# One list of steps for both layers of a streaming encoder, in place of two programs with a fence between them

## The chip, the cores and the metric

The kernel runs on the 8 cores of one Trainium2 chip. Each core takes one of the 8 prompt streams and one of the 8 sample streams, with its own copy of the weights, and no core waits for another. The metric is the device time in microseconds (us) of the slowest core. On each core five engines take their instructions in the order in which they are written: TensorE (PE in the rows, its weight loads PEld), VectorE (DVE), ScalarE (ACT), GpSimd (POOL) and SyncE (SP), which here only starts DMAs. Engines wait for one another by semaphores that the code counts by hand.

## The reference

Two layers over a prompt of 4096 frames and a sample of 32 frames, both 1024 wide, per stream:

```python
# layer 0, prompt; the sample runs the same with 15 + 512 rows of history
h = rmsnorm(x, norm_pre[0])
u, q, k, v, g_pool, g_att = split(h @ w_in_even)              # 6 x 512 columns
pool_out = multi_scale_pool(u)          # trailing means 2/4/8/16, minus token, 128x128 maps
att = band_attention(q, k, v, rel_bias) # 8 heads, own chunk of 64 and the 8 before
mixed = concat([pool_out * silu(g_pool), att * silu(g_att)])
x1 = x + rmsnorm(mixed @ w_out_even, norm_post[0])
# layer 1
h = rmsnorm(x1, norm_pre[1])
q, k, v, o, z, gates = split(h @ w_in_odd)                    # 5 x 1024 + 8 columns
# mLSTM, chunk by chunk: hc_t from C, n, m; then C, n, m advance (4 heads of 256)
out = layernorm(hc) * gain * sigmoid(o) * silu(z)
y = x1 + rmsnorm(out @ w_out_odd, norm_post[1])
```

The outputs are y for prompt and sample, and the last keys, values, pooling rows and mLSTM states of both.

## The kernel before, in words

Each engine's program is written from a list of steps. `l0_order` makes the list of layer 0, `l1_order` that of layer 1, and each engine walks the list and issues what the step means for it. So the list sets the order on all engines at once. The four PSUM banks of `pD` are handed out in a ring (`Banks`). The two layers are two separate blocks. At the end of a block each engine waits until every semaphore has its last value (`fence`), and layer 1 has its own SBUF and PSUM buffers, laid out over those of layer 0.

**Layer 0** works on 8 tiles of 512 frames, in rounds. Round r holds the attention of tile r: 20 groups in the later rounds, each a step `qk` (scores, L693), an exponential on ScalarE (L851), a product with a bias table on VectorE (L1075) and `pv` (L707). Between the groups stand "dense" items, 8 matmuls of 512 columns each: for tile r the gates `ga` (L638), for tile r-1 the output projection `out` (L645), for tile r+1 the projections V, k, u, q, gp (L630, L638). In round 7 there is no next tile. Its dense items are spread over the first 8 groups (`spread`), 12 groups follow without any, and then come the last tile's 8 `out` items. After them `sample_order` appends the whole layer 0 of the sample: its loads (`s_x`), projections (L630, L638), attention (L750, L760) and output.

The transposes of `h`, `att`, `ktok` and `outm` are DMAs that SP starts. A tile's `out` items wait for the transposes of its four `att` blocks (L1242).

**Layer 1** works on chunks, the sample first (`CHUNKS = ["s"] + list(range(NCH))`) and then 32 chunks of 128 prompt frames. Its `pool1` starts the weight loads from the float32 inputs, which the DMA casts to bf16 (L1850, L1851), and VectorE then multiplies each by its gain (`ws`, L1663). A chunk has the projections k, v, o, z (L1449), q (L1428) and `out` (L1459, for the chunk two before), 64 matmuls of 128 columns for q and 8 x 10 of 512 for the others; between them stand scores (L1481), the readout (L1491, L1496) and 8 state updates (L1504, L1807). Once in four chunks `gate` (L1439) starts a chain g1, g2, gT, g4 for the next four. A chunk's input takes a load (`ld`), a sum of squares on ScalarE (`sq`, L1549), two steps on GpSimd (L1860, L1862), a scaled copy on ScalarE (`h`, L1557) and a transposing DMA (L1914).

Of the kernel before, what the change touches and what calls it, by code (L numbers as in the profile page):

```python
# [21 lines left out]
class Sig:  # L22

    def __init__(self, nc, stack, name, marks, by=1):
# [5 lines left out]
        self.layer = 0  # L33

    def flat(self, key):
        out = (self.layer, self.name)
        for k in key:
            out += k if isinstance(k, tuple) else (k,)
        return out

    def tick(self, *key):
        self.n += self.by
        self.marks[self.flat(key)] = self.n
        return self.sem, self.by

    def at(self, *key):
        if "second" not in self.marks:
            return self.sem, 1
        return self.sem, self.marks[self.flat(key)]

    def now(self):

        return self.sem, self.n

# [14 lines left out]
class Banks:  # L69


    def __init__(self, marks, ring, layer=0):
        self.marks = marks
        self.layer = layer
# [6 lines left out]
    def fill(self, key, *areas):  # L81
        self.before[key] = [self.held[a] for a in areas if a in self.held]
# [4 lines left out]
    def ring(self, key):  # L87
        self.fill(key, self.n % self.size)
        self.n += 1

    def emptied(self, key, sig, *event):
        self.marks.setdefault(("emptied", self.layer, key), {})[sig.name] = event

    def free(self, key, sigs):
        out = []
        for k in self.before[key]:
            for name, event in self.marks.get(("emptied", self.layer, k), {}).items():
                out.append(sigs[name].at(*event))
        return out
# [11 lines left out]
    "g_set", "g_rs", "g_sum", "g_u", "g_res", "g_prs", "g_ln", "g_zero",  # L111
)
LOADS = (
    "d_const", "d_x0", "d_x1", "d_xq0", "d_xq1", "d_y0", "d_y1", "d_o0", "d_o1", "d_bias", "d_mask", "d_small", "d_wmix",
    "d_wV", "d_wk", "d_wu", "d_wq", "d_wgp", "d_wga", "d_wout", "d_ck", "d_cv", "d_x1s",
    "d_hT0", "d_hT1", "d_aT0", "d_aT1", "d_kT0", "d_kT1", "d_oT0", "d_oT1",
    "d_c1", "d_x10", "d_x11", "d_ctr0", "d_ctr1", "d_n", "d_w1g", "d_w1k", "d_w1o", "d_w1z", "d_w1v", "d_w1q", "d_w1out",
)
W0_COL = {"u": 0, "q": 512, "k": 1024, "V": 1536, "gp": 2048, "ga": 2560}

# [13 lines left out]
def l0_order(banks):  # L134

    order = []
    later = []

    def step(*s):
        order.append(s)  # L140
# [4 lines left out]
    def passed():  # L145
        for x in later:
            x[0] -= 1
        for x in [x for x in later if x[0] <= 0]:
            later.remove(x)
            order.append(x[1])  # L150
# [1904 lines left out]
```

## Time and profile before

| | |
|---|---|
| time, median of 3 runs | 1776.9 us (1775.41 lowest) |
| the profiled execution: time | 1771.94 us |
| the profiled execution: span of its slowest core, core 1 | 1770.4 us |
| spans of all 8 cores | 1747.0 to 1770.4 us |
| TensorE busy | 1469.7 us (83%) |
| VectorE, ScalarE, GpSimd busy | 941.0, 829.1, 261.1 us |
| DMA, mean | 97 GB/s |

The span runs from a core's first to its last instruction, 1.5 us less than the execution's own time. All times of trace rows count from the span's start. "Busy" sums an engine's instructions; it says nothing of which engine the others waited for.

### The profile page before, as it was taken

How to read it: one execution, taken by the hardware profiler on the slowest of the kernel's cores; microseconds unless marked ns; L12 is line 12 of the kernel's file. 1: busy time of each engine (PE TensorE's matmuls, PEld its weight loads, DVE VectorE, ACT ScalarE, POOL GpSimd, SP SyncE). 2: the span in 40 equal slices, each digit the busy share in tenths (PEclk: the TensorE clock that was granted, in tenths of full speed). 3: DMA queues.
4: the chain of work that ended last, by engine and by line, in shares of the span. 5: the costliest groups of instructions: out<-in, count | busy, mean ns of one | idle time of the engine just before them, and what ended most of it. 6: DMA issues, size and time to landing. Idle time of an engine off the chain costs nothing.

```text
span 1770.4 us, 32497 instructions; the slowest of 8 cores (1747.0 to 1770.4 us)
## 1 busy us (share of the span) xinstructions
PE 1469.7 (83%) x10167; PEld 778.0 (44%) x10167; DVE 941.0 (53%) x2178; ACT 829.1 (47%) x1405; POOL 261.1 (15%) x499
## 2 busy tenths in 40 slices
PE   4789999988999974500488999999999999999994
PEld 2334444443444432200244556555555655555551
DVE  2546465555555553200355666666666666666663
ACT  3446656555565441211134555555555555554441
POOL 2321312212121202020001111111111111110010
PEclk9899999999999976655699999999999999999997
DMA  9826152542525035199413234343423333432223
GB/s 190 139 66 146 49 153 54 126 110 72 138 67 161 20 105 126 36 151 189 105 38 83 74 90 108 79 102 90 108 73 102 96 87 95 88 84 63 64 60 91
DMA packets 207497, 171.75 MB, mean 97 GB/s; under 512 B 162365, under 2 KB 173909, under 8 KB 207330
## 3 DMA queue, kind: packets, MB, share of 16 engines
q1 hardware_dynamic: 186898, 147.50, 32.0%
q0 software_dynamic: 20432, 22.17, 8.8%
q8 instruction: 87, 1.43, 0.3%
q14 instruction: 80, 0.66, 0.1%
HBM read 116.06 MB, written 38.21 MB: 87 GB/s over the span
## 4 chain that ended last, share of the span: by engine, by line
PE 41%; DVE 4%; DMA 3%; issue 3%; ACT 3%; SPq 2%; POOL 1%; DVEq 0%; ACTq 0%; POOLq 0%
PE pD L1449 24%; PE pD L1428 6%; PE pD L1459 5%; DMA xr<-x1d 2%; PE pU L1504 2%; PE pR L1491 2%; SPq L1914 1%; PE pD L1439 1%; PE pD L1481 1%; PE pR L1496 1%; DVE W L1663 1%; ACT Cb L1606 1%; DVE AC L1681 1%; SPq L1934 1%; ACT L1587 1%
## 5 line engine op out<-in xcount | busy, mean ns | idle before, releaser
L1449 PE MATMUL pD<-W,hT 128*128 128x512 bf16 (+1 forms) x2112 | 501.7, 389 | 14.4 <-DVE W L1663 14.2
L1449 PEld LDWEIGHTS pD<-W,hT 128*128 128x128 bf16 (+1 forms) x2112 | 207.7, 100 | 247.2 <-issue 38.1
L630 PE MATMUL pD<-hT,W 128*128 128x512 bf16 x1024 | 253.8, 402 | 12.2 <-DVE W L1019 12.2
L851 ACT ACTIVATE ex<-pS 128x1024 bf16<-128x1024 f32 (+3 forms) x156 | 154.3, 989 | 67.8 <-PE pS L693 65.3
L1075 DVE TENSOR_TENSOR ex<-ex,E 128x512 bf16<-128x512 bf16 (+2 forms) x156 | 74.8, 480 | 208.4 <-ACT ex L851 207.8
L630 PEld LDWEIGHTS pD<-hT,W 128*128 128x128 bf16 x1024 | 100.3, 102 | 144.2 <-issue 48.9
L638 PE MATMUL pD<-W,hT 128*128 128x512 bf16 x544 | 133.5, 393 | 10.7 <-DMA hT<-h 5.9
L1807 DVE SCALAR_TENSOR_TENSOR Cf<-Cf,gsb,pU 128x257 f32<-128x257 f32 x264 | 115.6, 478 | 44.6 <-PE pU L1504 43.2
L1459 PE MATMUL pD<-W,outT 128*128 128x512 bf16 (+1 forms) x528 | 129.9, 390 | 10.9 <-DMA outT<-outm 6.1
L645 PE MATMUL pD<-W,mixedT 128*128 128x512 bf16 (+1 forms) x528 | 126.2, 390 | 9.9 <-DMA mixedT<-att 9.9
L1428 PE MATMUL pD<-hT,W 128*128 128x128 bf16 (+1 forms) x2112 | 126.7, 218 | 0.0
L1428 PEld LDWEIGHTS pD<-hT,W 128*128 128x128 bf16 x2112 | 121.3, 98 | 2.6 <-issue 0.9
L1868 POOL TENSOR_TENSOR ln<-ln,nhalf 128x2 f32<-128x2 f32 (+1 forms) x66 | 45.9, 695 | 482.6 <-DVE ln L1785 482.6
L1628 ACT ACTIVATE junk<-pD 128x512 bf16<-128x512 f32 (+1 forms) x66 | 39.2, 594 | 149.2 <-PE pD L1459 148.3
L707 PE MATMUL pN<-Vr,ex 128*128 128x65 bf16 x1200 | 65.3, 199 | 32.7 <-DVE att L960 25.4
L707 PEld LDWEIGHTS pN<-Vr,ex 128*128 128x128 bf16 x1200 | 58.5, 101 | 74.8 <-issue 45.1
L1606 ACT ACTIVATE Cb<-Cf,gsb 128x514 bf16<-128x514 f32 x132 | 87.7, 718 | 5.6 <-DVE Cf L1835 5.5
L638 PEld LDWEIGHTS pD<-W,hT 128*128 128x128 bf16 x544 | 50.6, 100 | 76.2 <-issue 26.5
L1459 PEld LDWEIGHTS pD<-W,outT 128*128 128x128 bf16 (+1 forms) x528 | 52.3, 100 | 70.8 <-issue 18.4
L645 PEld LDWEIGHTS pD<-W,mixedT 128*128 128x128 bf16 (+1 forms) x528 | 49.7, 100 | 74.9 <-issue 24.0
L1618 ACT ACTIVATE hc<-pR,ln 128x256 f32<-128x256 f32 (+1 forms) x132 | 67.1, 561 | 32.2 <-DVE ln L1791 32.2
L1736 DVE TENSOR_TENSOR wv<-pD,gsb 128x512 bf16<-128x512 f32 (+1 forms) x66 | 45.7, 692 | 63.3 <-PE pD L1449 63.3
(193 smaller groups left out, 1940.0 us busy)
## 6 DMA issues: line engine op xcount, KB each, us to landing
xr<-xp SPq DMA_DIRECT2D x32, 512.0 KB, 4.6
xq<-xp SPq DMA_DIRECT2D x32, 512.0 KB, 4.2
x1d<-xq SPq DMA_DIRECT2D x32, 512.0 KB, 4.0
xr<-x1d SPq DMA_DIRECT2D x32, 512.0 KB, 4.3
xq<-x1d SPq DMA_DIRECT2D x32, 512.0 KB, 4.6
yp<-xq SPq DMA_DIRECT2D x32, 512.0 KB, 2.7
W<-w1in POOLq DMA_DIRECT2D x5, 2048.0 KB, 51.3
W<-w0in POOLq DMA_DIRECT2D x6, 1024.0 KB, 43.6
```

Of the source, the lines that this page charges most:

```text
L630: i = e.matmul(out=out, lhsT=W0[:, kc, co:co + 128], rhs=rhs[:, kc, :], start=kc == 0, stop=kc == 7)
L638: i = e.matmul(out=bank(key)[0:nt, :], lhsT=lhs[:, kc, :], rhs=W0[:, kc, co:co + 512], start=kc == 0, stop=kc == 7)
L645: i = e.matmul(out=bank(key)[0:nt, :], lhsT=chunk(kc), rhs=W0[:, kc, 3072 + hf * 512:3584 + hf * 512], start=kc == 0, stop=kc == 7)
L707: t = e.matmul(out=pN[:, hh, i * 65:(i + 1) * 65], lhsT=ex[:, b, hh, i * 128:(i + 1) * 128], rhs=Vr[:, blk, 2 * hp + hh, :], start=j == 0 ...
L851: e.activation(out=ex[:, b, :, c0:512], in_=pS[:, :, c0:512], func=AF.Exp, scale=0.125).then_inc(*S["a_exp"].tick(s[1:]))
L1075: e.tensor_tensor(out=x, in0=x, in1=t, op=ALU.mult).then_inc(*S["v_PT"].tick(s[1:]))
L1428: i = e.matmul(out=ring(s)[:, f4 * 128:f4 * 128 + nt], lhsT=W1[:, kc, fc * 128:(fc + 1) * 128], rhs=hT[:, sl6(c), kc, 0:nt], start=kc == 0 ...
L1449: i = e.matmul(out=ring(s)[0:nt, :], lhsT=hT[:, sl6(c), kc, 0:nt], rhs=W1[:, kc, co:co + 512], start=kc == 0, stop=kc == 7)
L1459: i = e.matmul(out=ring(s)[0:nt, :], lhsT=outT[:, kc, 0:nt], rhs=W1[:, kc, co:co + 512], start=kc == 0, stop=kc == 7)
L1606: e.activation(out=Cb[:, sl2(c), hh, :, :], in_=Cf[:, hh, :, :], func=AF.Copy, scale=gsb[:, par(tile_of(c)), k:k + 1]).then_inc(*S["a_C"]. ...
L1618: i = e.activation(out=hc[0:nt, hh * 256:(hh + 1) * 256], in_=pR[0:nt, b, 0:256], func=AF.Identity, scale=ln[0:nt, 3, hh:hh + 1], bias=ln[ ...
L1807: e.scalar_tensor_tensor(out=Cf[:, hh, cc, :], in0=Cf[:, hh, cc, :], scalar=gsb[:, par(tile_of(c)), k:k + 1], in1=pU[:, cc, 0:257], op0=AL ...
```

## The change

- The two blocks and the fence between them become one block. `plan` makes one list for both layers; `l1_order` is a generator that `plan` advances (`next(second)`) at chosen places, so that steps of layer 1 stand between steps of layer 0. Names in PSUM and SBUF are shared: `pS` takes the place of `pR`, `pN` that of `pU`.
- The weights live in slots of one tile `W`; layer 1's k, q, o take over the slots that layer 0's V/k, u/q, gp/ga leave, z those of `hT` and `uT`, v a buffer over layer 0's attention buffers, and `out` the slot of layer 0's `out`.
- During rounds 0 to 5 GpSimd starts 48 DMAs that cast layer 1's weights from the float32 inputs to a bf16 copy in DRAM, `w1b`, in pieces of 128 x 1024 (step `wc`). Six loads of 2 MB without a cast bring them into the slots later (step `wl`).
- The sample's layer 0 moves into round 7, between the attention groups; round 7 has a `spread` of 14. Its attention is done in two score steps and one `pv` step.
- In layer 1 the prompt's chunks come first and the sample last, with its state in a buffer of its own; the sample's state export comes at the very end.

```diff
-CHUNKS = ["s"] + list(range(NCH))
+CHUNKS = list(range(NCH)) + ["s"]
...
+    pieces = [("call", ("wc", kind, kc)) for kind in W1_KINDS for kc in range(8)]
...
+        if r == NMT - 1:
+            items += [("s_cpool",), ("s_feat", "u"), ("call", ("s_pool",))] + outs_of(r - 1, 0) + outs_of(r - 1, 1)
+            items += [("s_feat", "q"), ("s_feat", "k")] + outs_of(r - 1, 2) + outs_of(r - 1, 3) + [("s_feat", "gp"), ("second",), ("second",)]
+            items += [("s_tok", kind) for kind in ("ga", "ut", "kt", "V")]
+            items += [("call", ("wl", "k"), ("wl", "q"))]
+            return items + mixes + [("s_mix",)]
...
+        if 0 <= r < 6:
+            n = len(items)
+            for i in range(8):
+                items.insert(n - (n * i) // 8, pieces[8 * r + 7 - i])
...
-        spread = len(groups) if r + 1 < NMT else 8
+        spread = len(groups) if r + 1 < NMT else 14
...
-    sample_order(banks, order)
+    step("mend")
+    step("wl", "o")
+    step("wl", "z")
+    next(second)
+    last = [x for j in range(4) for x in outs_of(NMT - 1, j)] + [("call", ("xq", "s")), ("out", "s", 0), ("out", "s", 1)]
+    for n, item in enumerate(last):
+        if n == 6:
+            step("wl", "v")
+        dense(item)
+        if item[0] == "out" and n in (1, 5, 8):
+            next(second)
...
+    step("wl", "out")
+    for _ in second:
+        pass
...
+                    elif kind == "wc":
+                        what, kc = s[1:]
+                        src = w1out[:, kc, :] if what == "out" else w1in[:, kc, W1_COL[what]:W1_COL[what] + 1024]
+                        e.dma_start(out=w1b[:, W1_KINDS.index(what), kc, :], in_=src).then_inc(*S["d_w1c"].tick(what, kc))
...
+                        e.dma_start(out=w1(what), in_=w1b[:, W1_KINDS.index(what)]).then_inc(*S["d_w1" + what].tick(0))
```

The generator of layer 1 stops at these places (`yield`), the first two between round 7's items, the third (the scaling of k) after group 19 of its 20 (statements joined here onto fewer lines):

```python
    put(("ld", 0)); put(("ld", 1)); prepare(0); prepare(1)   # prepare: sq, h, and the load two on
    yield
    prepare(2)
    yield
    put(("ws", "k"))
    yield
    put(("start",)); put(("k", 0, 0)); put(("ws", "q")); put(("k", 0, 1)); prepare(3); put(("q", 0, 0)); put(("q", 0, 1))
    yield
    put(("gate", 0)); put(("ws", "o")); prepare(4)
    yield
```

`order` rows below stand as they are in each program, without times. In round 7 TensorE before has dense items up to row 547, and then groups alone (L693 is `qk`, L707 `pv`):

```order
546 L645 MATMUL pD<-W,mixedT 128x512 x8
547 L677 MATMUL pD<-pooledT,wmixb 128x512 x4
548 L707 MATMUL pN<-Vr,ex 128x65 x8
549 L693 MATMUL pS<-qT,kR 128x256 x4
550 L707 MATMUL pN<-Vr,ex 128x65 x8
551 L693 MATMUL pS<-qT,kR 128x128 x2
```

TensorE at the end of round 7 in the change: after the last groups (L769, L783) come k and q of layer 1's first chunk (L1539, L1518), and then the last tile's `out` (L721) with the gate (L1529) between, and the sample's `out`:

```order
610 L783 MATMUL pN<-Vr,ex 128x65 x16
611 L1539 MATMUL pD<-W,hTa 128x512 x16
612 L1518 MATMUL pD<-hTa,W 128x128 x64
613 L721 MATMUL pD<-W,mixedT 128x512 x8
614 L1529 MATMUL pD<-hTa,Wg 36x128 x24
615 L1529 MATMUL pD<-hTb,Wg 36x128 x8
616 L721 MATMUL pD<-W,mixedT 128x512 x56
617 L721 MATMUL pD<-W,mixS 32x512 x16
618 L1539 MATMUL pD<-W,hTa 128x512 x16
```

Where the sample's layer 0 stood before, from row 579 on, there is nothing of it left behind the `out` items.

ScalarE in round 7 before has the exponentials (L851) of 12 groups in a row:

```order
374 L851 ACTIVATE ex<-pS 128x1024
375 L784 ACTIVATE junk,pms<-pD 128x512
376 L851 ACTIVATE ex<-pS 128x1024 x12
377 L784 ACTIVATE junk,pms<-pD 128x512 x8
378 L859 ACTIVATE junk,ms<-xr 32x1024
```

In the change the inputs of layer 1's first three chunks (`sq` L1649, `h` L1656) stand between two exponentials (L934):

```order
385 L934 ACTIVATE ex<-pS 128x1024
386 L962 ACTIVATE tg<-pD 128x128
387 L1649 ACTIVATE junk,ms<-xr 128x1024
388 L1656 ACTIVATE h<-xr,rs 128x1024
389 L1649 ACTIVATE junk,ms<-xr 128x1024
390 L1656 ACTIVATE h<-xr,rs 128x1024
391 L1649 ACTIVATE junk,ms<-xr 128x1024
392 L1656 ACTIVATE h<-xr,rs 128x1024
393 L967 ACTIVATE tA<-pD 32x512
394 L934 ACTIVATE ex<-pS 128x1024
```

Three pairs of steps have moved from the start of the second block into the attention of round 7.

VectorE in the change, at the end of round 7: the scaling of k (first L1757) stands before the last group's product (L1160) and the last normalisation (L1042 to L1051), those of q and o before the first eviction of an `out` (L1071):

```order
511 L1160 TENSOR_TENSOR ex<-ex,E 128x2x384
512 L1757 TENSOR_SCALAR W<-W,c_t 128x1024 x8
513 L1160 TENSOR_TENSOR ex<-ex,E 128x2x384
514 L1042 RECIPROCAL rc<-pN 128x8
515 L1046 TENSOR_TENSOR att<-pN,rc 128x2x4x64
516 L1051 TENSOR_TENSOR att<-att,ga 128x512
517 L1757 TENSOR_SCALAR W<-W,c_t 128x1024 x16
518 L1071 TENSOR_TENSOR ysb<-pD,gpost_t 128x512 x2
```

All the scalings stood in the second block before; three of the six now stand between steps of layer 0.

## Rows read from the trace of the kernel before

**Rows 1.** The page: the span, the busy line, DMA share in 40 slices (44 us each)
```profile
span 1770.4 us, 32497 instructions; the slowest of 8 cores (1747.0 to 1770.4 us)
...
PE 1469.7 (83%) x10167; PEld 778.0 (44%) x10167; DVE 941.0 (53%) x2178; ACT 829.1 (47%) x1405; POOL 261.1 (15%) x499
...
DMA  9826152542525035199413234343423333432223
```

**Rows 2.** Busy time by stretch: stretch and length, then each engine's, granted clock, DMA share, GB/s
```profile
640.00:680.00 40.00, 20.09 (x168) 9.81 (x167) 15.99 (x30) 13.58 (x16) 0.98 (x3) 0.55 0.28 78
680.00:720.00 40.00, 17.63 (x192) 9.76 (x190) 10.85 (x14) 9.62 (x25) 11.79 (x26) 0.68 0.68 141
720.00:750.00 30.00, 17.19 (x129) 8.41 (x126) 8.05 (x33) 5.49 (x16) 0.40 (x3) 0.72 0.03 8
750.00:800.00 50.00, 0.42 (x8) 0.34 (x8) 3.48 (x13) 8.06 (x10) 10.55 (x19) 0.53 0.94 149
800.00:850.00 50.00, 0.00 (x0) 0.00 (x0) 0.21 (x1) 4.99 (x8) 1.58 (x4) 0.50 1.10 191
850.00:900.00 50.00, 27.39 (x172) 14.27 (x173) 27.19 (x73) 11.30 (x20) 0.79 (x2) 0.67 0.20 54
```

**Rows 3.** TensorE in time: start, length, operation, in brackets the wait before
```profile
614.53 1.90 PE L638 MATMUL pD<-W,hT 128*128 128x512 bf16 x8
...
638.26 1.90 PE L645 MATMUL pD<-W,mixedT 128*128 128x512 bf16 x8
...
656.23 0.61 PE L693 MATMUL pS<-qT,kR 64*128 64x256 bf16 x4 [0.77 <-ACT ex L851]
...
675.62 16.89 PE L645 MATMUL pD<-W,mixedT 128*128 128x512 bf16 x64 [4.51 <-DMA mixedT<-att]
...
715.46 3.57 PE L630 MATMUL pD<-tg,W 128*128 128x32 bf16 x128 [1.99 <-DMA tg<-h]
718.96 7.13 PE L638 MATMUL pD<-W,tg 128*32 128x512 bf16 x32
```

**Rows 4.** The chain of work that ended last, from 768 to 867 us: start, length, what
```profile
768.21 16.84 DMA xr<-x1d
...
785.18 1.16 ACT junk L1549 x2
...
787.58 1.16 ACT h L1557
...
863.47 3.17 DVE W L1663 x8
```

**Rows 5.** DMA issues of the whole span: count, KB each, median us from issue to landing
```profile
xr<-x1d SPq DMA_DIRECT2D x32, 512.0 KB, 4.3
...
W<-w1in POOLq DMA_DIRECT2D x5, 2048.0 KB, 51.3
...
W<-w1out POOLq DMA_DIRECT2D x1, 2048.0 KB, 92.3
...
hT<-h SPq DMA_TRANSPOSE x61, 3.3
```

**Rows 6.** DMA issues from 750 to 870 us, while the weights load
```profile
xr<-x1d SPq DMA_DIRECT2D x6, 512.0 KB, 20.2
...
hT<-h SPq DMA_TRANSPOSE x5, 28.4
```

**Rows 7.** TensorE in layer 1: the first chunk's first k, q of chunks 3 and 31
```profile
905.12 1.90 PE L1449 MATMUL pD<-W,hT 128*128 128x512 bf16 x8
...
989.29 1.95 PE L1428 MATMUL pD<-hT,W 128*128 128x128 bf16 x32
...
1706.45 1.95 PE L1428 MATMUL pD<-hT,W 128*128 128x128 bf16 x32
```

**Rows 8.** TensorE's waits from 60 to 614 us: us in total, times, longest
```profile
PE pD L638 <- DMA hT<-h: 5.9, 3, 3.8
```

**Rows 9.** VectorE near the end: the product before the last chunk's output projection
```profile
1748.14 1.23 DVE L1800 TENSOR_TENSOR outm<-hc,sg 128x1024 bf16<-128x1024 f32 x1 [1.36 <-ACT hc L1618]
```

More of the change, by code:

```diff
@@ L79, in __init__, with fill @@
         self.n = 0
-    def fill(self, key, *areas):
-        self.before[key] = [self.held[a] for a in areas if a in self.held]
+    def fill(self, key, *areas, layer=0):
+        key = (layer, key)
+        self.before[key] = list(dict.fromkeys(self.held[a] for a in areas if a in self.held))
         for a in areas:
@@ L154, in dense @@
         if kind == "call":
-            order.extend(s for s in item[1:] if s[0] != "ld" or s[1] < 4 * NMT)
+            order.extend((0, s) for s in item[1:] if s[0] != "ld" or s[1] < 4 * NMT)
+            return
+        if kind == "second":
+            next(second)
             return
         banks.ring(item)
-        order.append(item)
+        order.append((0, item))
         passed()
@@ new lines, in round_items @@
+        if r == NMT - 1:
[4 more added lines that the diff above has]
+            return items + mixes + [("s_mix",)]
+        m = r + 1
+        nxt = {kind: [(kind, m, c) for c in range(4)] for kind in ("V", "k", "u", "q", "gp")}
@@ L232, in first, with pv, s_qk @@
         step("hTp", g)
-    pending = []
-    for r in range(-1, NMT):
-        if r == -1:
-            items = round_items(r)
-            first(0)
-            first(1)
-            step("wu", "V")
-            dense(items.pop(0))
-            first(2)
-            dense(items.pop(0))
-            first(3)
-            while items:
-                dense(items.pop(0))
-            step("e4")
-            continue
+    def pv(m, hp, j):
+        if j == 0:
+            banks.fill(("nd", m, hp), ("upd", 0), ("upd", 1))
+        step("pv", m, hp, j)
+        if j == 4:
+            step("norm", m, hp)
+    def s_qk(pr):
+        banks.fill(("S", "s", pr), "S")
+        step("s_qk", pr)
+    step("ld", 0)
+    step("ld", 1)
+    items = round_items(-1)
+    first(0)
+    first(1)
+    step("wu", "V")
+    dense(items.pop(0))
+    first(2)
+    dense(items.pop(0))
+    first(3)
+    while items:
+        dense(items.pop(0))
+    step("e4")
+    pending = []
+    for r in range(NMT):
         items = round_items(r)
@@ L468, in l1_order @@
         passed()
-    order.append(("end",))
-    return order
+    for i in range(5):
+        put(("ctr", "s", i))
+    put(("end",))
 def build_nc(marks):
@@ new lines, in build_nc, with fence, mend, mended @@
+        S1 = {n: OfLayer1(x) for n, x in S.items()}
+        B = Banks(marks, 4)
+        order = plan(B)
+        def fence(q):
+            for x in S.values():
+                q.wait_ge(x.sem, marks.get(("fence", x.name), 0))
+        def mend(*first):
+            for name in MENDED:
+                if name.startswith(first):
+                    marks[("mended", name)] = S[name].n
+        def mended(q):
+            for name in MENDED:
+                q.wait_ge(S[name].sem, marks.get(("mended", name), 0))
@@ L651, in pe0, with step @@
                 q.wait_ge(*S["v_const"].at("identb"))
-                for s in order:
+                def step(s):
                     kind = s[0]
@@ L1133, in sums, with pool0 @@
+                return step
+            def pool0(e, q):
                 def sums(m, ut, n):
```

1201 lines of the change are left out of this document (630 added, 571 removed).

## The prediction

> **What bounds the kernel now.** I read the page first: TensorE is busy for 1469.7 of 1770.4 us, and no other engine for more than 53% [rows 1]. So TensorE bounds the kernel wherever it is fed, and the question is where it is not. The stretches answer it: from 640 to 900 us TensorE is busy for 20.1 + 17.6 + 17.2 + 0.4 + 0 + 27.4 = 82.7 of 260 us, most of that at a granted clock of 0.50 to 0.72, that is largely at 1.2 GHz [rows 2]. Here lie 177 of the span's 301 idle us.
>
> TensorE in time shows what these stretches are [rows 3]. From about 642 us the attention groups of tile 7 go on with no dense item beside them, each waiting for its exponential; then a wait of 4.51 us for the last `att` transpose, and 64 matmuls of `out` from 675.6 to 692.5. Then the sample, with long waits for its loads, up to 748. The fence follows, and from 755 to 860 the chain of work holds loads and the scalings of weights, among them one load of a chunk's input that took 16.84 us [rows 4]: the DMA engines are full (share 0.94 and 1.10 [rows 2]). TensorE is full again from about 900 us, and 905.12 is where the first prompt chunk of layer 1 that runs at the steady pace begins its k [rows 7].
>
> **How I compare.** I follow one mark: the time T at which the first chunk that runs whole in layer 1 begins its k. Before it is chunk 0, at 905.12, with 32 whole prompt chunks behind it and 865.3 us to the end. In the change it is chunk 1, with 31 prompt chunks and the sample behind it. A whole chunk takes (1706.45 - 989.29) / 28 = 25.6 us [rows 7]. The sample's chunk has the same matmuls of 512 columns, since the weights are their moving side, q at a quarter of the columns (2 us less) and 16 transposes of its state (some 4 us more). At the end five more state exports stand behind the last outputs, but those of the prompt no longer wait for the product that ended at 1749.4 [rows 9]. I take these as even: 865 us after T, with 860 and 880 as ends.
>
> **The change part by part.**
>
> Rounds 0 to 6. The same work as before, up to 614.5 us, where round 7 begins [rows 3]. New are 48 casting DMAs, on GpSimd, which is busy for 15% of the span, and on the DMA engines. What such a cast costs: the loads with a cast were issued together, the third of five landed after 51.3 us and the sixth after 92.3 [rows 5]: 41.0 / 3 = 13.7 us for 2 MB written, so 1.7 us for a piece of 256 KB and 82 us for all, over some 470 us. The DMA share there is 0.2 to 0.5 in most slices [rows 1], so it goes up by 0.17 and stays below full. But a transpose or load that meets a piece lands up to 2 us later. TensorE waits only 5.9 us for `hT` in all of 60 to 614 us [rows 8], so there is slack. New waits of ScalarE, for the sample's row load in round 6, add a few us. I take 8 us, between 0 (all hidden; nothing here can gain, as no work is taken out) and 25 (half a us for each of the 48, all on the path).
>
> Round 7, dense part. 16 items of 8 matmuls of 512 columns (4 `ga`, 8 `out`, 4 of the sample) at 7.13 / 4 = 1.78 us, 3.6 us for the sample's feature projections [rows 3], and 14 groups. What a group costs beside dense work: from 614.53 to 638.26 lie 11 such items and 7 groups, so (23.7 - 19.6) / 7 = 0.6 us. Sum 28.5 + 3.6 + 8.4 + 1.5 for small matmuls = 42 us.
>
> A new wait in round 7. ScalarE must load, square, scale three chunks of layer 1 between two exponentials. Its queue is in order, so every later exponential waits. One chunk takes from 785.18 to the end of `h` at 788.7: 3.6 us, most of it the way over GpSimd and back [rows 4]; a load takes 4.3 us [rows 5]. The first load is issued just before, the third chunk's only after the first `h` and its transpose: 4.3 + 3.6 + 3.6 + 2 + 3.6 = 17 us in which no exponential runs. TensorE has two sample items and a pair of groups meanwhile, 5 us. So 12 us are lost, and 3 more by the lower clock that every such pause in this trace was followed by. Ends: 0, if the load is there early, and 20.
>
> Last groups and the first weights. The load of k and q waits for the last use of their slots, the sample's V. That is at 614.5 + 8 + 42 + 15 = 679.5 less 2. A load of 2 MB without cast has no row. By bytes, at the 191 GB/s that the fullest stretch reached [rows 2], it takes 11 us; by elements, like the loads with a cast, 13.7. I take 11.5, nearer to the first, since nothing is converted, and 2 for the issue. So k lands at 691, q at 702, o 714, z 725, and v 737. The last six groups go without dense items: 12 of them took from 642 to 671, 2.4 us each, so to 694; k's scaling (3.17 us [rows 4]) stands before the last product and waits for k until 691: 3 us more, 697. Then k and q of chunk 0 (four items; q scaled at 705), until 709.
>
> The output of tile 7. Its `out` items need the last `att` transpose, issued at about 699. Before, such a transpose landed in 3.3 us, but in the stage in which weights were loading in 28.4, and loads of inputs in 20.2 instead of 4.3 [rows 5, 6]. Exactly such a stage now lies here, with four weight loads queued. This is the dearest step of the transition: between 3.3 (709 is then the bound, q's) and the end of all queued weights. I take 25, near the measured one: 724. Then 10 `out` items and the gate, 20 us, 744, and o, z, o, z, v, v of chunk 0, 11 us, 755, and 2 for the chain of gates: **T = 757**.
>
> The Trainium skill, page "DMA: Bandwidth & Descriptors", section on queues, rings and completion order, says that a DMA engine takes turns between its queues a packet at a time and finishes a packet before it switches; a transpose of many small packets then pays one large foreign packet each, and this case's 28.4 us against 3.3 agrees in kind. By that rule larger packets than those of the casting loads would make it slower than measured, which is the heavy rival below. The same page's anatomy section gives 2 us plus bytes over 436 GB/s, 6.8 us for a load of 2 MB, where the rows of this case say over 10.
>
> **Sum.** 757 + 865 = 1622 us of span, 1.5 more for the execution's own time, as in the profiled one (1771.9 against 1770.4), and 5 more since the median of the runs shown lies 5 above the profiled one: **1628 us**, 8.4% below 1776.9.
>
> **Ends.** Low: no delay before round 7, no pause of ScalarE, transposes at 3.3 us, weights at 11: T = 614.5 + 42 + 14.4 + 7.3 + 20 + 11 + 3 = 712, v landed at 710; time 712 + 865 + 6.5 = 1584. High: weights at 13.7 each and the transpose behind k to z: these are in at 677.5 + 2 + 55 = 734, T = 734 + 33 + 3 = 770, with 17 more for rounds 0 to 6 is 787, and 15 more while `out` loads beside the first chunks' transposes: 1673.
>
> **Rivals.**
>
> Clean overlap, 1584 to 1612 (say 1598): the pause and the slow transposes both fail to appear. For it: in round 7 no other transfer competes until the weights start. Against: [rows 6].
>
> The page's rate: loads of 2 MB at 6.8 us. As a mechanism of this kernel: k to z are in at 707, the transpose behind them lands at once, `out` begins at 709, T = 742: 1613. Against it: 191 GB/s is the most that a stretch in [rows 2] shows.
>
> Heavy queueing, 1645 to 1680 (say 1660): the transposes, `hT` and `kT` of the first chunks too, wait for whole weight loads. For it: transposes have the smallest packets, and the new weight rows are contiguous.
>
> Slower than before, over 1812: the casts from DRAM to DRAM fill the DMA engines in rounds 0 to 5, so that each round waits for its transposes as the stage from 750 to 860 did. They do so from the point at which a piece costs more than 470 x 0.6 / 48 = 5.9 us of all engines, and eat the whole gain of 149 us at 5.9 + 149 / 48 = 9 us a piece, five times the 1.7 of the nearest row. Writes to DRAM with a cast have no row, so I don't call it impossible.
>
> It doesn't overlap: some wait in the new list (the wait for all of layer 0 at `start`, or the weights') holds layer 1 until the old order is in effect restored, within 2%. Only 55 us of pure weight loading and the fence would then be saved, and these alone are over 2%; so it needs two faults at once.
>
> **Chances.** The forecast's own case, 1612 to 1645: 0.45. Clean 0.18, the page's rate 0.05, heavy 0.25, slower 0.03, within 2% 0.04. The range 1585 to 1678 leaves out about 0.1 to 0.15. Two per cent, some 35 us, is about what a measurement of this kernel can tell from no change, so faster 0.93, same 0.04, slower 0.03.
>
> **What would show it.** In the profile after: round 7 starts within 0 to 25 us of 614.5; a gap of TensorE of some 12 us in its middle that ends with an exponential; k's weights land 11 to 14 us after their issue; the first `out` item of tile 7 waits for the `mixedT` transpose, and transposes there take 20 us or more; T near 757; TensorE busy still near 1465 us; pace of layer 1 still 25.6 us a chunk. The prediction is wrong if the rounds 0 to 5 grow by more than 5 us each, if the pause is absent, or if layer 1 runs at another pace.

## The result, and the profile after

The changed kernel takes 1684.7 us (median of four runs, 1681.4 to 1688.3) against 1775.4 us (median of three): a ratio of 0.9487, 95% interval 0.9461 to 0.9514. That is 5.1% less time, where 8.4% was forecast, and 6.7 us above the upper end of the range. On another chip the same kernel gave 0.9422 (0.9378 to 0.9466), so two chips differ by about as much as a small edit brings. Some executions of any kernel here are several per cent longer, with a lower clock on one half of the chip (cores 0 to 3 or 4 to 7); all times and ratios leave these out.

The page of the profile after, span, busy line and DMA share in 40 slices of 42 us:

```profile
span 1684.4 us, 32136 instructions; the slowest of 8 cores (1668.2 to 1684.4 us)
...
PE 1460.5 (87%) x10021; PEld 778.6 (46%) x10167; DVE 939.7 (56%) x2165; ACT 829.7 (49%) x1403; POOL 291.3 (17%) x546
...
DMA  9946547364646446567333343343353443332232
```

TensorE does the same work as in [rows 1], 1460.5 us (some records are missing; in the combined kernel below it is 1475.6), in a span 86 us shorter. The stretches that answer to [rows 2] (each engine's busy time, then granted clock, DMA share, GB/s):

```profile
640.00:680.00 40.00, 36.66 (x352) 19.51 (x358) 22.61 (x44) 24.55 (x41) 9.81 (x20) 1.00 0.75 122
680.00:720.00 40.00, 19.95 (x186) 9.72 (x186) 10.55 (x20) 17.76 (x29) 6.54 (x16) 0.74 0.54 148
720.00:760.00 40.00, 26.84 (x250) 15.99 (x252) 22.63 (x50) 14.43 (x21) 6.27 (x6) 0.70 0.77 240
760.00:800.00 40.00, 22.98 (x87) 9.46 (x87) 22.29 (x40) 14.02 (x29) 7.47 (x19) 0.79 0.71 240
800.00:850.00 50.00, 45.17 (x308) 25.15 (x312) 27.27 (x78) 21.46 (x36) 3.69 (x7) 0.91 0.35 85
```

From 640 to 850 TensorE is busy for 151.6 of 210 us; the 100 us in which it hardly moved are gone. TensorE in time, the rows that answer to [rows 3] and [rows 7] (start, length, operation, in brackets the wait before):

```profile
652.59 1.90 PE L714 MATMUL pD<-W 128*128 128x512 bf16 x7
...
708.08 0.60 PE L783 MATMUL pN<-Vr,ex 128*128 128x65 bf16 x8 [17.55 <-DVE att L1046]
...
710.99 5.64 PE L714 MATMUL pD<-W,hTs 128*32 128x512 bf16 x16
...
740.23 0.60 PE L783 MATMUL pN<-Vr,ex 128*128 128x65 bf16 x8 [3.03 <-DVE ex L1160]
741.05 5.76 PE L1539 MATMUL pD<-W,hTa 128*128 128x512 bf16 x15 [0.22 <-issue]
...
752.44 1.67 PE L721 MATMUL pD<-W,mixedT 128*128 128x512 bf16 x7
...
783.18 3.42 PE L721 MATMUL pD<-W,mixS 128*32 128x512 bf16 x8 [4.18 <-DVE ysb L1071]
...
798.64 0.98 PE L1559 MATMUL pD<-c_t,AC 4*128 4x4 f32 x8 [8.37 <-DVE ddg L1813]
...
800.00 10.69 PE L1539 MATMUL pD<-W,hTa 128*128 128x512 bf16 x39
```

The last row holds 40 matmuls (one has no record), of which the last 8 are chunk 1's k: T is 800.00 + 32/40 of 10.69 = 808.6 us. This gives the account of the prediction, each stretch by its own marks:

| stretch | forecast | measured | off by |
|---|---|---|---|
| start to round 7's first item | 622.5 | 652.6 | +30.1 |
| to the end of the sample's V | 57.0 | 64.0 | +7.0 |
| to layer 1's first k | 17.5 | 24.4 | +6.9 |
| to tile 7's first `out` | 27.0 | 11.4 | -15.6 |
| to the end of the sample's `out` | 20.0 | 34.2 | +14.2 |
| to T | 13.0 | 22.0 | +9.0 |
| T to the end | 865.0 | 875.8 | +10.8 |
| span | 1622.0 | 1684.4 | +62.4 |

**Rounds 0 to 6.** What grew in them shows on VectorE, in the waits for the residual rows `xq` (us in total, times, longest), from 160 to 580 us. Before, and then after:

```profile
DVE xq L994 <- DMA xq<-xp: 14.8, 12, 3.8
```

```profile
DVE xq L1079 <- DMA xq<-xp: 43.3, 15, 4.8
```

The load of `xq` has two slots. A slot is free only when the sum in it has been stored, so load, sum and store follow one another, and the sum stands in VectorE's queue ahead of `mixed` and the next product. The load's median went from 4.2 to 5.9 us, with nothing in the code of this chain changed.

What TensorE waits for in five rounds shows who stands behind VectorE. Before, from 150 to 540 us, and then after, from 160 to 580 us:

```profile
PE pN L707 <- DVE att L960: 21.5, 7, 4.2
PE pD L677 <- DVE mixedT L1059: 2.4, 1, 2.4
PE pD L645 <- DMA mixedT<-att: 1.4, 1, 1.4
```

```profile
PE pN L783 <- DVE att L1046: 28.8, 10, 4.2
PE pD L753 <- DVE mixedT L1144: 12.9, 5, 3.4
PE pD L721 <- DMA mixedT<-att: 7.8, 5, 4.0
```

Together 24 us more, 18 of them in waits for VectorE and 6 in waits for the transposes of `att`, whose median went from 2.5 to 4.1 us. The chain of work that ended last goes through the load of `xq` in the kernel after, for 20.1% of the time from 160 to 580 us.

**The pause.** ScalarE in round 7 after: the first load was waited for 5.62 us, the third chunk's 1.71, and no exponential runs from 686.4 to 704.9:

```profile
686.37 0.27 ACT L962 ACTIVATE tg<-pD 128x128 f32<-128x128 f32 x1
692.26 1.06 ACT L1649 ACTIVATE junk<-xr 128x1024 bf16<-128x1024 f32 x1 [5.62 <-DMA xr<-x1d]
...
700.95 1.06 ACT L1649 ACTIVATE junk<-xr 128x1024 bf16<-128x1024 f32 x1 [1.71 <-DMA xr<-x1d]
...
704.88 1.00 ACT L934 ACTIVATE ex<-pS 128x1024 bf16<-128x1024 f32 x1
```

**The weights.** Median us from issue to landing of the four loads k, q, o, z, all issued from 717.2 on, of the `att` transpose issued at 726.7 beside them, and of the last one, issued at 747.4; then the stretch of the loads (its last three numbers: clock, DMA share, GB/s):

```profile
W<-w1b POOLq DMA_DIRECT2D x4, 2048.0 KB, 19.6
```

```profile
mixedT<-att SPq DMA_TRANSPOSE x1, 19.3
```

```profile
mixedT<-att SPq DMA_TRANSPOSE x1, 2.4
```

```profile
718.00:742.00 24.00, 13.62 (x153) 8.25 (x154) 13.71 (x33) 8.10 (x10) 1.45 (x3) 0.58 0.93 319
```

The first of the four, k's, landed after 10.6 us, the last, issued at 718.9, after 26.6: 8.4 MB in 28.3 us are 296 GB/s, against the 191 of [rows 2] with a cast. So the weights were in at 745.5, before the last transpose was issued. A transpose among weight loads is as slow as forecast (19.3 us); the one that is waited for just did not meet them. The load that was issued last, at 788.9, took 8.9 us, where the prediction has 11.5. The Trainium skill, page "DMA: Bandwidth & Descriptors", section "Anatomy of one DMA", has 2 us plus the bytes at 436 GB/s, an estimate of 6.8 us for 2 MB; the 8.9 us of this trace lie above it.

### The profile page after: what moved, and what is told of

Same layout as the page of the kernel before. It is cut to its first block, busy times and chain, and to the rows that moved or that the text cites. A ratio compares the mean times of both kernels' runs of the same rounds, so it can differ in the third digit from the quotient of the medians.

```text
span 1684.4 us, 32136 instructions; the slowest of 8 cores (1668.2 to 1684.4 us)
## 1 busy us (share of the span) xinstructions
PE 1460.5 (87%) x10021; PEld 778.6 (46%) x10167; DVE 939.7 (56%) x2165; ACT 829.7 (49%) x1403; POOL 291.3 (17%) x546
## 3 DMA queue, kind: packets, MB, share of 16 engines
q0 software_dynamic: 21072, 34.75, 12.4%
## 4 chain that ended last, share of the span: by engine, by line
PE 62%; DMA 13%; DVE 10%; issue 7%; ACT 5%; SPq 1%; POOL 1%; another core or an unknown queue 1%; DVEq 0%; ACTq 0%; POOLq 0%
PE pD L1539 25%; PE pD L706 9%; PE pD L1518 6%; DMA xq<-xp 6%; PE pD L1549 6%; PE pD L714 3%; PE pD L721 3%; DMA W<-w0in 2%; PE pN L1594 2%; DVE tA L1025 2%; PE pS L1581 2%; DMA mixedT<-att 2%; PE pS L769 2%; PE pN L783 1%; ACT ex L934 1%
## 5 line engine op out<-in xcount | busy, mean ns | idle before, releaser
L1539 PE MATMUL pD<-W,hTa 128*128 128x512 bf16 (+1 forms) x1113 | 266.0, 386 | 2.4 <-issue 0.5
L706 PE MATMUL pD<-W 128*128 128x512 bf16 x1000 | 246.7, 397 | 15.0 <-DVE W L1104 11.2
L1539 PE MATMUL pD<-W,hTb 128*128 128x512 bf16 x927 | 226.2, 391 | 1.7
L934 ACT ACTIVATE ex<-pS 128x1024 bf16<-128x1024 f32 (+3 forms) x156 | 154.1, 988 | 75.5 <-PE pS L769 72.9
L1160 DVE TENSOR_TENSOR ex<-ex,E 128x512 bf16<-128x512 bf16 (+2 forms) x156 | 74.8, 480 | 206.3 <-ACT ex L934 205.8
L1539 PEld LDWEIGHTS pD<-W,hTa 128*128 128x128 bf16 (+1 forms) x1152 | 112.4, 99 | 126.6 <-issue 11.6
L706 PEld LDWEIGHTS pD<-W 128*128 128x128 bf16 x1024 | 99.1, 101 | 139.5 <-issue 41.4
L1539 PEld LDWEIGHTS pD<-W,hTb 128*128 128x128 bf16 x960 | 94.6, 100 | 104.9 <-issue 10.1
L714 PE MATMUL pD<-W 128*128 128x512 bf16 x522 | 131.0, 395 | 10.7 <-DMA W<-h 5.7
L1549 PE MATMUL pD<-W,outT 128*128 128x512 bf16 (+1 forms) x526 | 130.3, 393 | 10.6 <-DMA outT<-outm 6.2
L1911 DVE SCALAR_TENSOR_TENSOR Cf<-Cf,gsb,pN 128x257 f32<-128x257 f32 x256 | 111.9, 479 | 42.5 <-PE pN L1594 41.6
L721 PE MATMUL pD<-W,mixedT 128*128 128x512 bf16 x493 | 120.6, 391 | 14.4 <-DMA mixedT<-att 8.4
L783 PE MATMUL pN<-Vr,ex 128*128 128x65 bf16 x1200 | 66.1, 200 | 55.2 <-DVE att L1046 49.5
L783 PEld LDWEIGHTS pN<-Vr,ex 128*128 128x128 bf16 x1200 | 59.4, 102 | 98.3 <-issue 69.2
L714 PEld LDWEIGHTS pD<-W 128*128 128x128 bf16 x544 | 50.7, 101 | 74.9 <-issue 26.1
L1549 PEld LDWEIGHTS pD<-W,outT 128*128 128x128 bf16 (+1 forms) x528 | 52.7, 100 | 70.2 <-issue 18.4
L1718 ACT ACTIVATE hc<-pS,ln 128x256 f32<-128x256 f32 (+1 forms) x132 | 67.1, 560 | 34.9 <-DVE ln L1895 34.9
L721 PEld LDWEIGHTS pD<-W,mixedT 128*128 128x128 bf16 x512 | 48.1, 100 | 75.7 <-issue 26.8
L1838 DVE TENSOR_TENSOR wv<-pD,gsb 128x512 bf16<-128x512 f32 (+1 forms) x66 | 45.7, 692 | 64.3 <-PE pD L1539 64.3
```

The costliest lines, as they stand in the source:

```text
L706: i = e.matmul(out=out, lhsT=w[:, kc, c * 128:(c + 1) * 128], rhs=rhs[:, kc, :], start=kc == 0, stop=kc == 7)
L714: i = e.matmul(out=bank(key)[0:nt, :], lhsT=lhs[:, kc, :], rhs=w[:, kc, :], start=kc == 0, stop=kc == 7)
L721: i = e.matmul(out=bank(key)[0:nt, :], lhsT=chunk(kc), rhs=W[:, 3, kc, hf * 512:(hf + 1) * 512], start=kc == 0, stop=kc == 7)
L783: t = e.matmul(out=pN[:, hh, i * 65:(i + 1) * 65], lhsT=ex[:, b, hh, i * 128:(i + 1) * 128], rhs=Vr[:, blk, 2 * hp + hh, :], start=j == 0 ...
L934: e.activation(out=ex[:, b, :, c0:512], in_=pS[:, :, c0:512], func=AF.Exp, scale=0.125).then_inc(*S["a_exp"].tick(s[1:]))
L1160: e.tensor_tensor(out=x, in0=x, in1=t, op=ALU.mult).then_inc(*S["v_PT"].tick(s[1:]))
```

## The experiments

To tell stretches apart that differ by less than two cores do, I read the same marks on all 8 cores of each profile and give their medians: the first `out` of round 1; the mean length of the rounds 1 to 5, from first `out` to first `out`; the same of round 6; from round 7's first `out` to layer 1's first k; from there to chunk 1's q; from the sample's q (before: chunk 31's) to the end. All in us, beside the ratio to the kernel before.

```
                 out1   rounds  r6    to k   to q    tail   ratio (95%)
before           149.5  76.3    82.5                 64.5
after            161.6  82.1    84.8  77.6   67.3    77.0   0.9487 (0.9461-0.9514)
cast on load     157.9  77.0    86.1  79.1   91.7    73.4   0.9462 (0.9434-0.9489)
second half      161.8  77.2    85.5  78.6   65.2    77.0   0.9395 (0.9370-0.9420)
first half       169.5  85.9    84.0  77.6   67.3    76.9   0.9695 (0.9657-0.9733)
prepare early    158.7  80.9    85.4  70.1   67.5    77.0   0.9424 (0.9392-0.9456)
xq early         159.9  80.4    84.9  77.8   64.3    77.0   0.9439 (0.9419-0.9459)
gate w. late     155.2  80.3    87.1  80.3   65.2    77.0   0.9475 (0.9450-0.9499)
small pieces     157.7  76.7    86.9  79.3   89.4    77.2   0.9479 (0.9464-0.9494)
combined         154.8  78.3    89.2  71.5   64.1    76.9   0.9333 (0.9317-0.9350)
after again      161.3  81.7    85.9  77.5   64.4    76.9   0.9422 (0.9378-0.9466)
state early      158.9  81.0    86.4  79.0   65.3    75.9   0.9435 (0.9384-0.9486)
```

The four from "cast on load" shared a chip, the four from "xq early" another, "after again" and what follows a third; on which one "after" ran is not known. So, as far as is known, the changed kernel was measured beside "state early" and experiment 11 only, and the other comparisons with it go across chips. What such a comparison can tell is seen from the five kernels that are alike up to round 6 ("after", "prepare early", "xq early", "after again", "state early"): out1 is 158.7 to 161.6 in them, a round 80.4 to 82.1 and round 6 84.8 to 86.4. Smaller differences than these show nothing.

**1. No pieces: the casts on the weight loads.**

```diff
-            n = len(items)
-            for i in range(8):
-                items.insert(n - (n * i) // 8, pieces[8 * r + 7 - i])
...
-                        e.dma_start(out=w1(what), in_=w1b[:, W1_KINDS.index(what)])
+                        e.dma_start(out=w1(what), in_=w1out if what == "out" else w1in[:, :, W1_COL[what]:W1_COL[what] + 1024])
```

> The 48 casting pieces of rounds 0 to 5 are left out; the six weight loads read the float32 inputs and cast on the way, as in the kernel before. Theory A (the pieces make the residual loads of xq late, VectorE waits for them in order and TensorE behind it): the rounds 1 to 5, 82.3 us each in the profile after, go back to the 77 of before, so round 7 begins some 25 us earlier; the loads, 13.7 us for 2 MB by the first rows, are still in when q is scaled; in all 1655 to 1665 us. Rival B (the rounds are longer for another reason: the shared slots, the new constants, another order): rounds stay at 82 us and the time at 1680 or above. The first 11 us up to the first output projection of round 1 (150 before, 161 after) should stay with A too, since they are lost before the first piece is issued.

1675.3 us, 0.9462. The rounds are back at 77.0 us, and VectorE's wait for `xq` over the same 420 us at

```profile
DVE xq L1077 <- DMA xq<-xp: 18.4, 15, 3.4
```

So the pieces cost 5.1 us a round, 26 us. But the time is above the 1655 to 1665 us expected, and the ratio is only 0.0025 below the change's first one, 4 us with intervals that overlap, and above its second: from layer 1's first k to chunk 1's q it now takes 91.7 us, 24 more. The DMA issues from 680 to 790 us show why (count, KB each, median us to landing):

```profile
W<-w1in POOLq DMA_DIRECT2D x5, 2048.0 KB, 33.1
...
hTb<-h SPq DMA_TRANSPOSE x3, 10.0
mixedT<-att SPq DMA_TRANSPOSE x2, 13.3
```

This is the stage that I had forecast for the changed kernel: loads with a cast, and transposes that wait among them. Casting ahead does avoid it, and gave all of it back in the rounds. The tail is 3.6 us shorter here than in the changed kernel; experiment 4 has the same loads and 77.2 us, so the loads don't explain it, and the cause is open.

**2, 3. The pieces in the one or the other half of a round.**

```diff
             n = len(items)
+            last = max(i for i, x in enumerate(items) if x[0] == "k" ) + 1
             for i in range(8):
-                items.insert(n - (n * i) // 8, pieces[8 * r + 7 - i])
+                items.insert(n - ((n - last) * i) // 8, pieces[8 * r + 7 - i])      # second half
+                items.insert(last - (last * i) // 8, pieces[8 * r + 7 - i])         # first half, the other kernel
```

The two added lines at the end belong to one kernel each, shown here together.

> The same 48 pieces, but the 8 of a round stand behind the last k item, in the half of a round in which no residual load runs. Theory A: 1 to 2 us of growth a round are left instead of 5, so 15 to 25 us less: 1660 to 1670 us. Rival C (it is the volume of the casts, or their 0.6 us each on GpSimd, wherever they stand): 1680 to 1688 us, no change.

> The same 48 pieces, but the 8 of a round stand ahead of the last k item, where the residual loads are. Theory A: the growth of a round doubles, to 8 to 12 us, and the time is 1700 to 1725 us. Rival C (volume or GpSimd time): no change, 1680 to 1688 us.

1663.3 us (0.9395) and 1713.1 us (0.9695), both as theory A expects: the same 48 DMAs on the same chip, 50 us apart, or 53 by the ratios. The rounds take 77.2 and 85.9 us; with the pieces spread over the whole round it was 82.1. By the marks five rounds make 44 us of it, and 8 more lie ahead of round 1's first `out`. VectorE's wait for `xq` from 160 to 580 us, second half and then first half:

```profile
DVE xq L1080 <- DMA xq<-xp: 16.1, 15, 2.2
```

```profile
DVE xq L1079 <- DMA xq<-xp: 59.5, 15, 8.4
```

With 14.8, 16.1, 18.4, 43.3 and 59.5 us of waiting the rounds take 76.3, 77.2, 77.0, 82.1 and 85.9 us. The load of `xq` has 27.0% of the chain that ended last over these 420 us with the pieces in the first half, 20.1% in the changed kernel and 7.0% without pieces; in the second half it isn't among the chain's large parts. Theory A is shown: it is not the volume of the casts alone (rival C), nor anything that the casts do not touch (rival B). One part isn't separated from it: the `out` items, which wait for the transposes of `att`, stand in the first half too, and these transposes have 5.0% of the chain in the changed kernel, 2.9% with the pieces in the first half and under 1% without pieces.

**4. Bytes, or GpSimd's time?**

```diff
-                        src = w1out[:, kc, :] if what == "out" else w1in[:, kc, W1_COL[what]:W1_COL[what] + 1024]
-                        e.dma_start(out=w1b[:, W1_KINDS.index(what), kc, :], in_=src)
+                        src = w1out[0:16, kc, :] if what == "out" else w1in[0:16, kc, W1_COL[what]:W1_COL[what] + 1024]
+                        e.dma_start(out=w1b[0:16, W1_KINDS.index(what), kc, :], in_=src)
```

> As the first experiment, with the casts on the weight loads, but the 48 pieces are issued all the same, each with an eighth of its rows (16 of 128 partitions), and nobody reads them. Theory A (the bytes and the queues of the DMA engines delay the residual loads): rounds 1 to 5 take 76 to 77.5 us, as without pieces, and the time is that of the first experiment within 5 us. Rival J (GpSimd's 0.6 us for each of the 48, in front of its small steps in the norm chain): rounds stay near 82 us, about 25 us above the first experiment.

1679.4 us, 0.9479 against 0.9462 of the first experiment (4 us by the times, on two chips), and rounds of 76.7 us. The 48 instructions took GpSimd 0.60 us each, as long as before (0.62), and cost nothing that can be seen; what they move does. From 160 to 580 us that is 1.28 MB in 1248 packets, in place of 10.23 MB in 5617, so bytes and packets are not told apart. Rival J falls.

**5. Layer 1's first inputs, apart and early.**

```diff
     put(("ld", 0))
     put(("ld", 1))
+    yield
     prepare(0)
+    yield
     prepare(1)
     yield
...
+            items += [("second",), ("s_cpool",), ("s_feat", "u"), ("call", ("s_pool",))] + outs_of(r - 1, 0) + [("second",)] + outs_of(r - 1, 1)
+            items += [("s_feat", "q"), ("s_feat", "k")] + outs_of(r - 1, 2) + [("second",)] + outs_of(r - 1, 3) + [("s_feat", "gp"), ("second",)]
```

> The two first input loads of layer 1 and the sq and h of its chunks 0, 1 and 2 stand apart, ahead of and between the output items of round 7, instead of all in one place. Theory D (ScalarE's 18 us from 686.4 to 704.4, three loads and norms in a row between two exponentials, stop TensorE for 17.6 us and leave the clock low behind it): 15 to 22 us less, 1662 to 1670 us. Rival E (another wait takes its place, because the weights of k land only some 15 us after 717 and hold the last group): at most 8 us less, 1677 us or more.

The pause is gone; the longest wait of TensorE in round 7 is now this one:

```profile
686.21 0.39 PE L771 MATMUL pS<-qT,kR 64*128 64x512 bf16 x2 [3.27 <-ACT ex L936]
```

But from round 7's first `out` to layer 1's first k it takes 70.1 us in place of 77.6: of 17.6 us of pause 7.5 come back. Four waits of 1.6 to 3.3 us stand in its place, around the `sq` and `h` that still come between exponentials, and the last groups still run without dense items beside them, at a clock of 0.52 from 707 to 726 us. The time, 1670.7 us (0.9424), is 14 us less than the first measurement of the changed kernel, but its ratio is that of the second one. So the 7.5 us rest on the marks alone (the other kernels with these loads have 77.5 to 80.3 there), and the expected 15 to 22 did not come. Theory D has the place right and twice the size; rival E has the size, but not by its reason: the last group waits 3.03 us as before, for VectorE's scaling of k, with the weights in.

**6. The last tile's residual rows early.**

```diff
     step("wl", "z")
+    step("xq", 4 * NMT - 4)
+    step("xq", 4 * NMT - 3)
     next(second)
...
```

The rest of the edit takes these two steps out of the list `last`, and moves its counts by two.

> The loads of the residual rows of the last tile's first two chunks are issued ahead of layer 1's start and of its input transposes, not behind them. Theory F (the outputs of tile 7, 38 us from 752.4 to 790 in the profile after, are paced by a chain of residual load, sum and store whose first load was issued only at 757.2, because SyncE takes its queue in order and stood at the transpose of chunk 3): the chain ends 5 to 10 us earlier, 1674 to 1680 us. Rival G (the weights that load beside it set the pace, or the chain of gates): no change, 1682 to 1688 us.

SyncE's queue in the profile after shows what the edit moves: the first of these loads stands behind a transpose that waits for chunk 3's `h`, and is issued 10 us after the last `att` transpose:

```profile
747.42 1.19 SPq L1348 DMA_TRANSPOSE mixedT<-att  x1
753.91 1.24 SPq L2008 DMA_TRANSPOSE hTb<-h  x1
...
757.20 0.53 SPq L1384 DMA_DIRECT2D xq<-xp  x1
```

1671.0 us, 0.9439 (0.9419 to 0.9459), within the interval of "after again"; the changed kernel was not run on this chip. From layer 1's first k to chunk 1's q it is 64.3 us; the changed kernel has 67.3 in one profile and 64.4 in the other. So 3 us at most, below the 5 to 10 expected: theory F is not shown. The spread of the cores is plainer than the median. Of the changed kernel's eight cores four had 69 to 72 us there in the first profile and three in the second, and one with the edit; but "second half" and "gate w. late" have two each without it, so this doesn't show the edit either. In the first profile these four cores carry a wait of 8.4 to 10.3 us for the gate's step, the others one of 2.3 to 3.7. On the profiled core it is the 8.37 us above. VectorE stood at the sum of the sample's output, for a load that can start only when the rows of the last tile's third chunk, which had the slot before, are stored, with the gate's step behind it:

```profile
797.02 1.27 DVE L1079 SCALAR_TENSOR_TENSOR xq<-ysb,prs,xq 32x1024 f32<-32x1024 f32 x1 [8.30 <-DMA xq<-xs]
798.23 0.16 DVE L1813 TENSOR_TENSOR ddg<-dd,c_t 4x16 f32<-4x16 f32 x1
```

**7. The gate's weights late.** The two loads of `Wg` move from the start of GpSimd's program behind the last piece, and `init`, their scaling, from round 1 to round 7.

```diff
-            if (r, n) == (1, 0):
+            if (r, n) == (NMT - 1, 0):
...
+                        if (what, kc) == ("out", 7):
+                            e.dma_start(out=Wg[:, :, 0:4], in_=w1in[:, :, 5124:5128]).then_inc(*S["d_w1g"].tick(0))
+                            e.dma_start(out=Wg[:, :, 32:36], in_=w1in[:, :, 5120:5124]).then_inc(*S["d_w1g"].tick(1))
```

> The two loads of layer 1's gate weights, 4 columns a row in many small packets, are issued behind the last casting piece in round 5, not at the start; their scaling stands at the start of round 7. Theory H (they are in the way of the first tile's weights and inputs and cost the 6 us that the kernel with no pieces still loses up to the first output projection, 156.3 against 149.9): 4 to 8 us less, 1677 to 1681 us. Rival I (the start is longer by the other constants that are loaded there, or by the new order): no change.

The first `out` of round 1 is at 155.2 us in place of 161.6. The kernels with the same start had 158.7 to 161.6, so 3.5 to 6.4 us earlier, in the direction of theory H. Up to 92 us, 352 packets are under 512 B, where the changed kernel has 2432. In the whole time (1676.7 us, 0.9475) nothing of it is seen: the interval lies across those of the changed kernel. Round 6 and the way to k are 2 us longer each. The two combined kernels below, also with late gate weights, and with no piece in round 0, have 154.8 and, on cores 0 to 3, 158.3. So theory H is likely at the start, its size is uncertain, and nothing of it is shown in the time.

**8. Together.** The pieces in the second half of rounds 1 to 6, with the edits of 5, 6 and 7.

> All that helped or may help together: the pieces in the second half of the rounds 1 to 6 (none in round 0), layer 1's first inputs prepared apart from one another, the residual loads of the last tile early, the gate weights late. If the parts are independent: 1684 less 21 (second half), 13 (preparation), 6 (last tile), 6 (gate weights) and 8 (round 0 free of pieces), about 1630 us, 1622 to 1645. If they cover one another (the next wait is that for k's weights, which land some 15 us after their issue): 1645 to 1655 us.

1653.0 us (1651.7 to 1656.1), 0.9333 (0.9317 to 0.9350): the fastest kernel here, 27 us below the changed kernel's first ratio and 16 below its second. That is the range of the second expectation, not of the first, but not by its reason: the last group waits for k's scaling as before (3.04 us), with the weights in. The first summed sizes that were read from times on different chips. By the marks the stretches give 6.8, 19.0, 6.1 and 3.2 us against "after", and round 6 takes 4.4 back, 30.7 in all, near the 27. Round 6 takes 89.2 us. It now has pieces beside the sample's loads, but experiment 11 has none there and 87 to 88 us, so most of its growth is something else, and open.

**9. The changed kernel again, and 10. the sample's state early.**

```diff
-    for i in range(5):
-        put(("ctr", "p", i))
+    for which in ("p", "s"):
+        for i in range(5):
+            put(("ctr", which, i))
     put(("xq", p))
     put(("out", p, 0))
     put(("out", p, 1))
     while later:
         passed()
-    for i in range(5):
-        put(("ctr", "s", i))
```

> The changed kernel once more, on the chip of the experiments, since the parts of some of them (5 to 12 us) are near the difference between two chips. If the chips are alike 1684 us; if the experiments' chip is faster, as the ratios of the kernel before hint (1772 against 1776), 1678 to 1682 us.

> Only the order of the last steps is changed: the five exports of the sample's state stand ahead of its output projection, not behind it. Theory K (part of the 12.5 us by which the end, from the last chunk's q on, is longer than before is the second set of exports, which stands on SyncE behind the store of the sample's output and takes 15 us to the end): 4 to 9 us less from the last q to the end, 68 to 73 us in place of 77, and 4 to 9 us less in all. Rival L (the exports pass through two buffers, load by load, and only push the outputs back by as much): no change.

Both ran on a third chip, not on that of the experiments before them. 1676.9 and 1678.5 us, 0.9422 and 0.9435. The tail is 75.9 us in place of 76.9: 1 us, not 4 to 9. Rival L holds, but for that 1 us.

**11. Together, with round 6 free of pieces.**

> As the combined kernel, with all 48 pieces in the second half of the rounds 1 to 5 (10, 10, 10, 9, 9), so that round 6 is free of them, and with the sample's state exported ahead of its output. Theory A with K: round 6 goes back from 89.2 to some 85 us, the rounds 1 to 5 stay at 77 to 79, the end is 4 to 9 us shorter: 1653 less 4 and less 6, about 1643 us. If nine or ten pieces a round are too many for its quiet half, the rounds grow by 1 us each and the time is 1648 us or more.

1668.2 us on the third chip, 0.9347 (0.9299 to 0.9396), no better than 0.9333. On its cores 0 to 3 the rounds 1 to 5 take 80.1 us, with 78.3 in the combined kernel, and round 6 87.8, not some 85, though it has no pieces. So the rounds grew by 1.8 us, which the second expectation has for nine or ten pieces in the quiet half; its time of 1648 us or more holds too. That the number of pieces is the cause is not shown, as one profile of four cores stands behind it.

## Why the prediction was wrong, step by step

- **Rounds 0 to 6, the step that failed.** I took 8 us with an end of 25; it was 38 on the slowest core, and this alone carries the time out of the range. The price of a piece was nearly right. The queue of the casts, from 160 to 580 us, with 39 pieces (packets, MB, share of 16 engines):

```profile
q0 software_dynamic: 5617, 10.23, 18.3%
```

  18.3% of 420 us over 39 is 2.0 us each, where I had 1.7. Wrong was whom I let it meet. I looked at [rows 8], TensorE's waits for `hT`, found 5.9 us, and concluded that there was slack. The transfer without slack was the residual load, which TensorE never waits for: VectorE does, and the wait was already there before, 14.8 us in total, hidden. Experiments 1 to 4 show it: 26 us, by what the pieces move and by their place in the round. The prediction had named this sign itself: it is wrong if a round grows by more than 5 us, and the rounds 1 to 5 grew by 5.8 each.
- **The start.** 8.4 us of the first 12 stay without any piece (157.9 against 149.5); I had put nothing there without a piece. The two loads of the gate's weights, 16 KB in all, which my sum doesn't have, are 3.5 to 6.4 us by experiment 7; what the rest is stays open.
- **The pause of ScalarE.** Mechanism and place right, 17.6 us where 12 and 3 for the clock stood. But spreading its steps gives back 7.5 (experiment 5), half of the price that I wrote.
- **Last groups.** 6.9 us more, since I had left out the sample's attention that now stands among them: 40 matmuls from 726.2 to 730.4 with a wait of 2.18 ahead. The wait of 3 us at k's scaling came as forecast (3.03), but not for the load: k's weights were in.
- **The transpose of tile 7's output.** The dearest step of the transition, 25 us, did not happen: 2.4 us. I sized four loads at 11.5 us each, 46 us, from loads with a cast; without one they were in after 28.3. The transpose was issued 30 us behind the first load, where I had 20 to 22, since the last groups took longer. So the rate alone would have left it some 7 us among the loads, and the rest is by luck. The rival that I gave 0.05 had this right: the transposes behind k to z land at once. It rests on the fit in the Trainium skill, page "DMA: Bandwidth & Descriptors", section "Anatomy of one DMA". Experiment 1 shows the forecast stage, with casts: transposes of 10.0 and 13.3 us at the median, not 25.
- **The outputs.** 34.2 us for 20. The rate of 16.89 us for 64 matmuls in [rows 3] was of a stage without layer 1's steps on ScalarE and VectorE. Here `sq`, `h`, the gate chain, a scaling of weights and the `xq` chain stand between the evictions. TensorE waits 1.52 us for chunk 3's transposed `h`, 4.19 for ScalarE in the gate chain and 4.18 for VectorE, and its matmuls take the other 24.3 us. The clock fell too, 0.70 and 0.79 in the two stretches. That the two errors, -15.6 and +14.2, nearly cancel is luck.
- **To T, and the rest.** 9.0 us over; the one large wait in it is the 8.37 us behind the sample's residual rows, where I had 2 for the chain of gates. From T on 875.8 us, inside my 860 to 880: the pace is the same (25.6 us a chunk), the tail 12.5 us longer. What lengthens it is open; the order of the exports is 1 us of it.
- **The signs.** Faster by over 2% with 0.93 was right, and so were the gap in round 7, k's load (10.6 us, where I had 11 to 14) and the untouched pace. Wrong were the growth of the rounds, round 7's start within 25 us, T near 757, and the first `out` item of tile 7 waiting for its transpose. The heavy rival, 1645 to 1680 us, ends near the measured time, but for another reason: nothing on TensorE's path waits for whole weight loads.

## What to carry to other kernels

Before background transfers are added, look for the transfers whose wait is hidden on any engine, not only on the one that bounds: a load with two slots between load, sum and store has no slack, and the bounding engine shows the delay only through its neighbours. Then put the new transfers where those chains rest; here the place alone was worth some 50 us. A price for a load should come from one of its own kind: 2 MB took 13.7 us in a series with a cast and 28.3 / 4 = 7.1 without one, a factor of nearly two.

## What the runs showed of the hardware

- 2 MB from DRAM to SBUF without a cast landed in 8.9 to 12.4 us alone beside smaller traffic, four of them in a row in 28.3 us (296 GB/s), with a median of 19.6 us from issue to landing. With a cast from float32, four in a row and a fifth later, the median was 33.1 us.
- Casts of 128 x 1024 from DRAM to DRAM took 2.0 us each of all 16 DMA engines (39 of the 48, from 160 to 580 us), and 0.6 us each of GpSimd.
- Two loads of 8 KB each, cut into rows of 4 columns, are small in bytes, not in packets: up to 92 us 2432 packets are under 512 B with them and 352 without. With them behind the weights' loads round 1's first `out` came 3.5 to 6.4 us earlier, in one profile.
- A transpose landed in 2.4 us with nothing large beside it, and in 19.3 us beside four loads of 2 MB.
- A pause of TensorE of 17.6 us brought 7.5 us when its steps were spread.
